# Decode compression by whole batches: 256 columns a product, the values' products one step later, and h kept in DRAM meanwhile

**Profile.** The page is one execution under the profiler, slowest core; times in us unless marked ns, Lnnn a source line. Parts: engine busy times, 40 slices in busy tenths (PEclk is TensorE's granted clock), DMA queues, the critical chain, the costliest instruction groups (busy, mean ns, idle before and its releaser), DMA issues. The chain is left out here.

```text
span 1903.1 us, 35879 instructions
## 1 busy us (share of the span) xinstructions
PE 1750.1 (92%) x13471; PEld 1389.6 (73%) x13471; DVE 904.9 (48%) x1963; ACT 707.9 (37%) x1311; POOL 104.5 (5%) x250
## 2 busy tenths in 40 slices
PE   5999999997998888799999996999995999998998
PEld 2787456445776555478888884999964999997775
DVE  1320344566435777635555544522256444455454
ACT  2222121143122666534444444422143455555342
POOL 0000000000000000022211200000000111110000
PEclk8899999998998999989999997999997999998999
DMA  8455111473721410066666644222231233333132
GB/s 317 157 212 179 44 51 50 129 241 104 179 69 51 163 59 1 20 190 214 213 220 206 216 155 128 84 89 89 66 129 45 67 88 88 88 88 102 57 105 73
DMA packets 190513, 229.65 MB, mean 121 GB/s; under 512 B 22743, under 2 KB 143516, under 8 KB 190115
## 3 DMA queue, kind: packets, MB, share of 16 engines
q1 hardware_dynamic: 181454, 198.92, 32.7%
q0 software_dynamic: 8960, 29.37, 4.8%
HBM read 212.72 MB, written 23.85 MB: 124 GB/s over the span
## 5 line engine op out<-in xcount | busy, mean ns | idle before, releaser
L227 PE MATMUL ps<-h_high,up_split_weights 128*128 128x272 f32 x1408 | 235.9, 290 | 6.5 <-DVE h_low L215 6.5
L227 PEld LDWEIGHTS ps<-h_high,up_split_weights 128*128 128x128 f32 x1408 | 199.8, 190 | 6.6 <-issue 6.6
L227 PE MATMUL ps<-h_low,up_split_weights 128*128 128x272 f32 x704 | 146.0, 289 | 0.0
L1970 PE MATMUL ps<-dc_segments_fm,cmp_w_sb 64*128 64x128 f32 x2048 | 139.5, 280 | 0.3 <-DVE dc_segments_fm L2009 0.3
L1970 PEld LDWEIGHTS ps<-dc_segments_fm,cmp_w_sb 64*128 64x128 f32 x2048 | 122.5, 187 | 18.6 <-issue 18.6
L2985 PE MATMUL ps<-ffn_out_split_weights,ffn_out_split_lhs 128*128 128x512 f32 x528 | 127.9, 401 | 1.5 <-DVE ffn_out_split_lhs L3052 1.5
L2985 PEld LDWEIGHTS ps<-ffn_out_split_weights,ffn_out_split_lhs 128*128 128x128 f32 x528 | 99.8, 191 | 35.3 <-issue 9.2
L2063 POOL DMA_DIRECT2D weights<-in_cache_cmp_kv x112 | 60.4, 539 | 1039.8 <-issue 1039.8
L227 PEld LDWEIGHTS ps<-h_low,up_split_weights 128*128 128x128 f32 x704 | 111.6, 190 | 0.0
L227 PE MATMUL ps<-h_high,branches_split_weights 128*128 128x272 f32 x512 | 89.7, 296 | 7.1 <-DVE h_low L215 7.1
L1954 PE MATMUL ps<-ident_sb,weights 128*128 128x128 f32 x512 | 84.7, 304 | 2.6 <-ACTq L2586 2.4
(11 more groups left out here) (543 smaller groups left out, 3469.7 us busy)
## 6 DMA issues: line engine op xcount, KB each, us to landing
slc_pages<-in_cache_slc_kv SPq DMA_DIRECT2D x256, 128.0 KB, 2.5
weights<-in_cache_cmp_kv POOLq DMA_DIRECT2D x112, 256.0 KB, 3.9
weights<-in_w_in SPq DMA_DIRECT2D x13, 2048.0 KB, 8.5
weights<-in_w_up SPq DMA_DIRECT2D x44, 512.0 KB, 4.6
ada_rest_weights<-in_w_ada SPq DMA_DIRECT2D x16, 1024.0 KB, 7.8
mlstm_fm_then_residual<-in_state_C SPq DMA_DIRECT2D x8, 1024.0 KB, 6.3
out_s_C<-c_new SPq DMA_DIRECT2D x8, 1024.0 KB, 8.5
win_rows<-in_cache_win_kv SPq DMA_DIRECT2D x16, 512.0 KB, 4.4
```

The lines of the kernel that those rows point to most:

```text
L227: last = pe.matmul(out(half), a[:, k, c0:c0 + P], b[:, k, half * HALF:(half + 1) * HALF], start=k == 0 and n == 0, stop=k == KT - 1 and n ...
L1970: last = pe.matmul(out[:, :, self.wide * h:self.wide * (h + 1)], s.w1[AD * o:AD * (o + 1), kv, at].rearrange("p a e -> p (a e)"), self.xt[ ...
```

**Old kernel.**

| | before |
|---|---|
| time, median of 3 (lowest to highest) | 1903.03 us (1894.92 to 1905.01) |
| the profiled execution: its time, its span | 1904.77 us, 1903.1 us |
| TensorE busy over the span; VectorE; ScalarE | 1750.1 us (92%); 904.9 us (48%); 707.9 us (37%) |
| stretch 893 to 936 us (about one decode step): TensorE busy, granted clock, DMA | 42.25 of 43 us, 0.92, 217 GB/s |
| stretch 1150 to 1190 us (last step and start of the branches) | 24.01 of 40 us, 0.67, 127 GB/s |
| products of the compression (L1970), records, busy over the span | 2048, 139.5 us |
| VectorE adds that rebuild h (L2288) | 8, median 682 ns |

**Computes.**

```python
def compress(kv, w1, pe, w2):
    B, S = kv.shape[:2]
    nseg = S // CMP_STRIDE
    seg = kv[:, :nseg * CMP_STRIDE].reshape(B, nseg, CMP_STRIDE, 2, A_KV_HEADS, A_HEAD_DIM)
    first = jnp.einsum('bnskgd,ksde->bnkge', seg[:, :-1], w1[:, :CMP_STRIDE])
    second = jnp.einsum('bnskgd,ksde->bnkge', seg[:, 1:], w1[:, CMP_STRIDE:])
    pe_bias = jnp.einsum('ksd,ksde->ke', pe, w1)
    hid = jax.nn.gelu(first + second + pe_bias[:, None, :])
    return jnp.einsum('bnkge,kef->bnkgf', hid, w2)
```

**Modification.** Each kind (keys, values) gets one buffer for the whole batch: the keys in the place of the two old buffers, the values in the place of h. A product then covers 256 columns, both halves of the pages and both pairs of groups, and there are 64 of them per batch instead of 128. The keys of batch b + 1 are still multiplied in step b, at its end; the values of batch b are multiplied, biased, put through the GELU and compressed in step b itself, so that the head leaves the values' products out and the last step has them. Semaphores are one a kind. h is stored to DRAM while the mLSTM of the prompt runs and loaded back in the last decode step; the rebuilding adds are gone.

```diff
...
             s.ring.load(sp, 1, matrix(a["w_in"][0], 512 * 7))
+            sp.dma_start(s.h_resting, s.ht[:].rearrange("p k n -> p (k n)")).then_inc(s.h_stored, 16)
             for h in range(MH):
...
         self.turns, self.lead = self.units * self.quarters, len(banks) // 2
-        self.xt = sb("segments_fm", [P, 2, STRIDE, 2, self.wide])
+        in_place_of_h = s.ht[:].rearrange("p k n -> p (k n)")[:, 0:STRIDE * 2 * self.n]
+        self.xt = [sb("key_segments_fm", [P, STRIDE, 2, self.n]), in_place_of_h.rearrange("p (t g n) -> p t g n", t=STRIDE, g=2)]
         self.second = sb("second_half", [AD, 2, 2, 2, self.n])
         self.hid = sb("hidden", [AD, 2, 2, 2, self.n - 1])
-        self.turned, self.moved, self.moved_odd, self.used, self.shifted, self.added, self.gelu, self.out = [
-            s.semaphore(f"{name}_{n}") for n in (
-                "x_turned", "x_moved", "x_odd_moved", "x_used", "second_ready", "hidden_in_ready", "hidden_ready", "compressed")]
+        self.turned, self.moved, self.moved_odd = [s.semaphore(f"{name}_{n}") for n in ("x_turned", "x_moved", "x_odd_moved")]
+        self.used, self.shifted, self.added, self.gelu, self.out = [
+            [s.semaphore(f"{name}_{kind}_{n}") for kind in ("key", "value")] for n in (
+                "x_used", "second_ready", "hidden_in_ready", "hidden_ready", "compressed")]
...
-    def tensor_mix(self, pe, t, u, piece, pieces):
+    def tensor_mix(self, pe, t, kv, piece, pieces):
         s, n = self.s, self.n
-        h, kv = u // 2, u % 2
         if piece == 0:
-            done = t * (self.turns // 2) + ((u + 1) * self.quarters // 2 + self.lead)
+            last_unit = self.units - 2 + kv
+            done = t * (self.turns // 2) + ((last_unit + 1) * self.quarters // 2 + self.lead)
             pe.wait_ge(self.moved, done)
...
             for o in range(2):
-                out = s.ps[:, o, 2 * n * kv:2 * n * (kv + 1)].rearrange("e (p n) -> e p n", p=2)
-                last = pe.matmul(out[:, :, self.wide * h:self.wide * (h + 1)],
-                                 s.w1[AD * o:AD * (o + 1), kv, at].rearrange("p a e -> p (a e)"),
-                                 self.xt[AD * o:AD * (o + 1), u % 2, at], start=at == 0, stop=at == STRIDE - 1)
+                out = s.ps[:, o, 2 * n * kv:2 * n * (kv + 1)]
+                last = pe.matmul(out, s.w1[AD * o:AD * (o + 1), kv, at].rearrange("p a e -> p (a e)"),
+                                 self.xt[kv][AD * o:AD * (o + 1), at].rearrange("p g n -> p (g n)"),
+                                 start=at == 0, stop=at == STRIDE - 1)
         if piece == pieces - 1:
-            last.then_inc(self.used, 1)
+            last.then_inc(self.used[kv], 1)
...
-        for u in range(self.units + 1):
-            if u < self.units and u % 2 == 0:
+        for u in range(self.units):
+            if u % 2 == 0:
                 loaded(u // 2)
             for q in range(self.quarters):
-                if u < self.units:
-                    self.tensor_turn(pe, source, t, u, q)
-                if u > 0:
-                    self.tensor_mix(pe, t, u - 1, q, self.quarters)
-
-    def tensor_second(self, pe, t=0):
+                self.tensor_turn(pe, source, t, u, q)
+                if u == self.units - 1:
+                    self.tensor_mix(pe, t, 0, q, self.quarters)
+
+    def tensor_second_keys(self, pe, t=0):
         s, m = self.s, self.n - 1
-        pe.wait_ge(self.gelu, t * 2 + 1)
+        pe.wait_ge(self.gelu[0], t + 1)
         for o in range(2):
...
             last = pe.matmul(out, w2, self.hid[:, 0, o], start=True, stop=True)
-        last.then_inc(self.out, 1)
-        pe.wait_ge(self.gelu, t * 2 + 2)
+        last.then_inc(self.out[0], 1)
+
+    def tensor_second_values(self, pe, t):
+        s, m = self.s, self.n - 1
+        pe.wait_ge(self.gelu[1], t + 1)
         for g in range(G):
             last = pe.matmul(s.ps[0:m, 5, AD * g:AD * (g + 1)], self.hid[:, 1, g % 2, g // 2, :], s.w2[:, 1, :], start=True, stop=True)
-        last.then_inc(self.out, 1)
+        last.then_inc(self.out[1], 1)
...
+        h, kv = u // 2, u % 2
         v = u * self.quarters + q
-        if q < 2:
-            eng.wait_ge(self.used, t * self.units + (u + 1))
+        if u < 2 and q < 2:
+            eng.wait_ge(self.used[kv], t + 1)
         eng.wait_ge(self.turned, t * self.turns + (v + 1))
-        gp, first = q * 4 // self.batch, q * 4 % self.batch
+        gp, first = q * 4 // self.batch, self.batch * h + q * 4 % self.batch
         per = 4 * P // STRIDE
         at = first * P // STRIDE
-        copy(self.xt[:, u % 2, :, gp, at:at + per], self.bank(v).rearrange("p (s n) -> p n s", n=STRIDE)).then_inc(done, 1)
+        copy(self.xt[kv][:, :, gp, at:at + per], self.bank(v).rearrange("p (s n) -> p n s", n=STRIDE)).then_inc(done, 1)
...
-            def restore(k):
-
-                dve.tensor_tensor(s.ht[:, k, 0:SEQ], s.hat_rounded[:, k, 0:SEQ], s.ht_rounded[:, k, 0:SEQ], ALU.add)
-
...
             ring.load_part(sp, 1, matrix(a["w_branch_m"][0], 0, 256))
+            sp.wait_ge(comp.used[1], NB + 1)
+            sp.dma_start(s.ht[:].rearrange("p k n -> p (k n)"), s.h_resting).then_inc(h_back, 16)
+            sp.wait_ge(h_back, 16)
...
-                def mix(u, q):
+                def mix_keys(q):
                     if more:
-                        comp.tensor_mix(pe, b + 1, u, q, 4)
+                        comp.tensor_mix(pe, b + 1, 0, q, 4)
+
+                def mix_values(q):
+                    comp.tensor_mix(pe, b, 1, q, 4)
...
                 turn_pages(0, 1)
+                pe.wait_ge(o_placed, b + 1)
+                mix_values(0)
                 turn_pages(0, 2)
...
-                turn_pages(1, 0)
-                turn_pages(1, 1)
-                mix(0, 0)
-                mix(0, 1)
+                mix_values(1)
+                mix_values(2)
                 pe.wait_ge(c_copied, b + 1)
                 pe.matmul(s.ps[0:QR, 5, 320:320 + NBLK + 1], pcT[:, 0, :], cover[:], start=True, stop=True).then_inc(imp_done, 1)
-                turn_pages(1, 2)
                 turn_keys(2)
...
                 pe.matmul(s.ps[:, 5, 360:360 + NBLK + 1], same_gt[:], imp[:, 0, :], start=True, stop=True).then_inc(imp_done, 1)
+                mix_values(3)
+                turn_keys(3)
+                turn_pages(1, 0)
+                turn_keys(4)
+                turn_keys(5)
+                score(1)
+                turn_pages(1, 1)
+                turn_keys(6)
+                turn_keys(7)
+                turn_pages(1, 2)
+                score(2)
                 turn_pages(1, 3)
-                turn_keys(3)
-                mix(0, 2)
-                mix(0, 3)
-                for q in range(4):
-                    if q < 3:
-                        turn_keys(2 * q + 4)
-                        turn_keys(2 * q + 5)
-                    turn_pages(2, q)
-                    score(q + 1)
-                    mix(1, q)
-                for q in range(0, 4, 2):
-                    turn_pages(3, q)
-                    turn_pages(3, q + 1)
-                    mix(2, q)
-                    mix(2, q + 1)
+                turn_keys(8)
+                turn_keys(9)
+                turn_pages(2, 0)
+                score(3)
+                turn_pages(2, 1)
+                comp.tensor_second_values(pe, b)
+                turn_pages(2, 2)
+                score(4)
+                turn_pages(2, 3)
+                turn_pages(3, 0)
+                mix_keys(0)
+                turn_pages(3, 1)
+                mix_keys(1)
                 turn_probabilities(0)
-                mix(3, 0)
-                mix(3, 1)
+                turn_pages(3, 2)
+                mix_keys(2)
                 turn_probabilities(1)
-                mix(3, 2)
+                turn_pages(3, 3)
+                mix_keys(3)
                 turn_probabilities(2)
-                mix(3, 3)
                 pe.wait_ge(p_moved, b * 3 + 3)
+                pe.wait_ge(values_packed, b + 1)
                 pe.wait_ge(values_in, b * IN + IN)
...
                 if more:
-                    comp.tensor_second(pe, b + 1)
+                    comp.tensor_second_keys(pe, b + 1)
                 pe.wait_ge(o_copied, b + 1)
...
             comp.tensor_first(pe, source, lambda h: pe.wait_ge(cmp_in[h], HALF_IN))
-            comp.tensor_second(pe)
+            comp.tensor_second_keys(pe)
             with pe.Fori(0, NB - 1) as b:
...
                 move_pages(0, 2)
-                move_pages(1, 0)
                 act.wait_ge(w_max, b + 1)
                 act.activation(sw[:], sw[:], ACT.Exp, bias=nmax[:, 2:3], accum_out=sums[:, 2:3]).then_inc(w_exp, 1)
-                move_pages(1, 2)
                 move(2)
                 move(3)
+                comp.scalar_shift(act, b, 1)
+                move_pages(1, 0)
                 move(4)
                 move(5)
-                move_pages(2, 0)
                 move(6)
```

(70 more changed lines are left out.)

**Predicted.** The prediction took the decode steps as bound by the key loads, released by the last key turn, with TensorE's later work hidden. Its terms, -3 - 11 + 7 - 2 = -9 us, gave 1894 us, range 1878 to 1910.

**Outcome.** Change in run time: +0.79%.

The kernel became slower: 1914.67 us (median of 8 runs, 1911.03 to 1922.01) against 1899.85 us before (8 runs on the same chip); the ratio is 1.0079, with a 95% interval of 1.0058 to 1.0101. The profiled execution took 1913.95 us with a span of 1912.3 us, 9.2 us above the 1903.1 us of the span before. TensorE's busy time fell from 1750.1 to 1738.7 us.

The account below looks back on a forecast made before the run.

Parts of the forecast that it names:

- a step is about 20 us to the last key turn plus about 23 us for the key load: Decode step: about 20 us from first to last key turn, then about 23 us for issue and landing of the key load.
- the front, from first to last key turn, gets 0.5 us shorter: Decode step up to its last key turn: four value pieces (7.2 us) replace six old (6.6), two page turns (1.1) leave.
- the products save 3.2 us of TensorE a step: Compression products of a decode step: 8 new pieces take 14.4 us of TensorE against 17.6 us for 16 old ones.
- The forecast price of a new piece: Compression products: a piece of 16 records of 256 columns takes about 1.8 us, at 107 ns a record.
- -3 us for seven steps: Decode loop: 0.5 us less a step ahead of the last key turn, 3 us over seven steps.
- -11 us for the head: Head of the decode stage: value products, one shift and one GELU leave it, 11 us less.
- +7 us for the last step: Last decode step: it takes the values back, about 7 us more, since its end hangs on the scores.
- -2 us for the rebuilding adds, h's store and reload hidden: Prompt attention: the eight adds that rebuild h leave, 2 us less; storing and reloading h hides.
- The way to the other side: Front halves of steps: longer key waits keep TensorE's clock low, 2.5 us more in seven steps, 1912 us; slower had 0.18.

**Why the prediction was wrong.**

The forecast was 1894 us (1878 to 1910), most likely a little faster; the kernel took 1914.7 us, 0.8% slower than before (1899.9). The main cause: the values' GELU was moved into the middle of each decode step, between ScalarE's copies. With its two table loads of 1.28 us it keeps ScalarE from emptying a PSUM bank for 3.3 us, and TensorE waits 2.2 us for that copy in each of seven steps. With a table-free Identity in place of the GELU (the result is then another) the kernel took 1886.9 us, with the GELU and the small product that needs it moved back, behind the Exp of the selected scores, 1897.6 us, and with two more table loads at the same place 1948.6 us: wait and time follow the table loads in both directions.

The Trainium skill, "ScalarE: Activation LUTs", section "What ACT_TABLE_LOAD costs", gives 1283 ns for the load and a drain beside it, about 2.66 us a switch. The load agrees (1.28 us). The drain doesn't show here: the function began 0.01 us after the load's end, and two more switches with two small functions of 0.20 us lengthened TensorE's wait by 3.0 us, 1.5 us each.

At the full clock a step took 42.3 us before, 45.1 after, and 43.0 after without the table loads: 2.2 us of the loss are the table loads and 0.7 us the new order. In the mean of six steps the loss is 1.9 us and not 2.8, because the granted clock was below 1.00 in five of them before and in three after. "Key turns" below are TensorE's transposes of the selected keys; the last one of a step releases the next key load. "Weighing" is the product of the probabilities with the values, near the end of a step.

Point by point:

- *That a step is about 20 us to the last key turn plus about 23 us for the key load, so that TensorE's work behind the last key turn is free.* This step failed. It held before, by a small margin: TensorE waited 0.3 to 1.3 us for the keys' DMA. It was carried over to the new order without checking the part behind the last key turn for new waits; the GELU's new place on ScalarE has no term in the sum at all. That part, up to the weighing, went from 19.6 to 23.7 us at the full clock and up to 26.1 us where the clock fell, and with it TensorE's chain became the limit: not one wait for a key DMA is left in the trace after.
- *That the front, from first to last key turn, gets 0.5 us shorter: four value pieces for six old pieces and two page turns.* It didn't change: 19.5 us before, 19.4 after, at the full clock. The six old pieces had cost 6.2 us and not 6.6, the four new ones cost about 7.6 and not 7.2. The prediction took a row at 930.64 for the first key turn; that is the second, and the first, at 928.88, had waited 0.32 us for the keys' DMA. So that front was 21.4 us, part of it at the low clock.
- *That the products save 3.2 us of TensorE a step.* Too high. At the full clock a step's busy TensorE fell by 0.53 us, from 40.97 to 40.44. Cut back to 128 columns in the same order, a piece takes 1.88 instead of 1.83 us. The forecast price of a new piece, about 1.8 us, was nearly right (16 records take 1.83 to 1.93 us from their start to the next group's), but it took the old price from lone pieces of 16 records, 1.1 us, which hold the change of group; two in a row took 1.98 us.
- *-3 us for seven steps.* This is the term that turned the sign: six steps from key load to key load came to +11.5 us, and the seventh, up to its weighing, to +6.5 us, +18 us in all.
- *-11 us for the head.* Right: the first key turn comes at 828.3 instead of 840.2 us, 11.9 us earlier, 0.9 us of which was there before the stage began.
- *+7 us for the last step.* It was 3.4 us from the seventh weighing to the end of the stage; TensorE's busy time there rose by 4.1 us, at a higher granted clock (0.82 instead of 0.71).
- *-2 us for the rebuilding adds, h's store and reload hidden.* The stages ahead ended 0.9 us earlier in the profiled execution, and 2.9 to 4.1 us earlier in those of the six kernels built from this one, none of which changed them. So a term of 2 us can be neither confirmed nor denied here. h's reload held nobody up.
- *The way to the other side: a longer wait for keys and more time at the low clock, 1912 us.* Near in number, wrong in mechanism: nothing waited for keys, and the mean clock over the six steps rose from 0.94 to 0.96.

The second part of the loss is the order itself. In the old order products stood between the page turns and hid the copies; now eight page turns follow the last key turn, the first five of them with only scores and one short product between. Without the GELU's table loads TensorE still waited up to 1.4 us in each step for one VectorE copy. Moving that copy ahead of two reductions, with the GELU already moved, took the kernel from 1897.6 to 1891.0 us, 0.4% under the kernel before. Undoing the move of the values' products isn't the remedy: with them back in the step before, the GELU at its end and the turns of the probabilities behind the keys' products, the kernel took 1915.6 us. TensorE then waited only 0.2 us for ScalarE's page copy, but 1.6 us in the front of each step, where those products had stood, and at several smaller places.

What stays open is the clock. The same 2.2 us wait was followed by a lower clock in three of six steps (up to 47.4 us) and not in the others (45.1 us). With the products cut back to 128 columns the clock was below 1.00 in all six steps, 0.91 in the mean, and the kernel 11 us slower than the change, though a piece cost only 0.05 us more. And of the 14.8 us between the medians the two profiles show 9.2.

**What to carry to other kernels.**

When the order of work changes, check each engine's queue at the new place for what it now holds back, not only the busiest engine's sum: a function that needs another activation table can cost its two loads almost in full where it stands between copies that free PSUM banks (3.3 us of ScalarE, 2.2 us of TensorE's waiting here). Where its engine waits anyway it costs less, but whoever needs its result moves with it: behind the Exp of the selected scores it took the 2.2 us wait away and left TensorE waiting 4.9 us for it in the last step, whose end came 2.3 us later than without the GELU. A loop bound by two chains of nearly equal length gains little from shortening one and loses at once when one grows. Price a change of matmul shape from long runs of either shape, start to start, since lone short groups hold a share that doesn't scale.

**What the runs showed of the hardware.**

- f32 products of 64-row operands, alternating between the two halves of the partitions, occupy TensorE by their columns: 16 records of 256 columns 1.83 us and 32 of 128 columns 1.88 us, start to the next group. Both are 4096 columns, 2.2 columns a nanosecond at a granted clock of 1.00 (2.4 GHz), so less than one column a cycle. The Trainium skill, "TensorEngine Tiling (Array Packing)", section "Key Properties", says that different tiles can execute in parallel; by that rule these halves could overlap, and the trace shows no sign of it for this form, with all 128 output rows written by both.
- The length of the longest wait doesn't tell whether the granted clock falls. Behind a wait of 2.2 us it fell in three of six steps (to 0.50 in a window of 5 us of one of them), and not at all in the three others of the same kernel. With no table loads, and waits of up to 1.4 us, it stayed at 1.00 over all six steps; in the kernel before, with waits of 0.3 to 1.3 us for the keys' DMA and 0.4 us for the GELU, it was 0.92 in five of six.
- A page copy into the memory that h had held cost what it cost elsewhere (0.59 us on ScalarE, 0.69 us on VectorE); h's reload of 2.2 MB, started at 1173.1 us and landed about 13 us later, was waited for by nobody; the next stage's first load started at 1192.88 us.
